# Gates of the modulation as row sums of transposed weights, and one transfer instead of two in the shuttle of the activations

## The edit

The gates are now computed as the shifts and scales are: the host passes all of `w_ada` transposed, VectorE sums along its rows into eight columns of `gcol`, one 32 x 32 block transpose turns them into rows (`grow_t`), four small stores put these in HBM (`scr_m`) and one load spreads the row over the 128 partitions. ScalarE and TensorE no longer take part, and the loads of `b_ada` rows go. All nine vectors are made in order, and all are finished before the first branch product. The shuttle stores and loads both halves of the rows in one transfer each: 1,024 elements a partition. The tables of lags have other values throughout.

```diff
-MODS = (0, 1, 2, 3, 4, 6, 7, 5, 8)
...
-LAG = {("attn", "sums"): 5, ("attn_a", "wait"): 25, ("attn_as", "round"): 12, ("attn_as", "wait"): 5,
...
+LAG = {("attn", "sums"): 5, ("attn_a", "wait"): 24, ("attn_as", "round"): 0, ("attn_as", "wait"): 2,
...
-ADA = {"attn": 0, "ffn1": 4, "ffn2": 8, "merged": 8, "mix": 11, "mixT": 0, "mlp": 4, "u_ffn1": 4, "u_ffn2": 5,
-       "u_mlp": 3, "y": 7, "yb": 5}
-LO = {"attn": 3, "begin": 2, "ffn1": 3, "ffn2": 0, "merged": 0, "mix": 3, "mixT": 3, "mlp": 1, "u_ffn1": 0,
-      "u_ffn2": 4, "u_mlp": 0, "y": 0, "yb": 2}
+ADA = {"attn": 0, "ffn1": 4, "ffn2": 23, "merged": 0, "mix": 8, "mixT": 0, "mlp": 4, "u_ffn1": 4, "u_ffn2": 0,
+       "u_mlp": 3, "y": 8, "yb": 19}
+LO = {"attn": 3, "begin": 5, "ffn1": 2, "ffn2": 5, "merged": 0, "mix": 3, "mixT": 3, "mlp": 0, "u_ffn1": 0,
+      "u_ffn2": 1, "u_mlp": 0, "y": 0, "yb": 0}
...
-    land_m = Ring([sb(f"land_m{i}", [128, 512], c=sY) for i in range(4)])
+    land_m = Ring([sb(f"land_m{i}", [128, 1024], c=sY) for i in range(2)])
...
-    sG = ExitStack()
-    gates_lo = [sb(f"gate_lo{i}", [128, D], f32r, c=sG) for i in range(2)]
-    rows_hi = [sb(f"row_hi{i}", [128, 512], f32r, c=sG) for i in range(3)]
-    sG.close()
...
+    blocked = sb("blocked", [128, 1024], c=sS)
...
+    gcol, grow_t = sb("gcol", [128, 32]), sb("grow_t", [128, 32])
...
+    scrM = nc.dram_tensor("scr_m", (3, D), f32, kind="Internal").ap()
...
-    scrU = nc.dram_tensor("scr_u", (4, 128, 512), f32, kind="Internal").ap()
+    scrU = nc.dram_tensor("scr_u", (2, 128, 1024), f32, kind="Internal").ap()
...
-    ADAS = [(m, i) for m in MODS for i in range(8)]
+    ADAS = [(m, i) for m in range(9) for i in range(8)]
...
             for n, (m, i) in enumerate(ADAS):
-                row = m % 3 == 2
-                while row and i % 4 == 3 and rowr.held.count(None) < 2:
-                    yield
                 araw.drop(n)
                 if n + 2 < len(ADAS):
                     araw.take(n + 2)
-                if row and i % 4 == 3:
-                    rowr.take("ada", n)
-                    rowr.take("ada", n, "hi")
                 seg("ada")
+                if i == 7:
+                    done.add(("ada", m))
                 yield
-                if row and i % 4 == 3:
+                if m % 3 == 2 and i == 7:
                     seg("ada")
                     yield
-                    misc.take("ada", n)
                     seg("ada")
-                    misc.drop("ada", n)
-                    rowr.drop("ada", n, "hi")
-                    rowr.drop("ada", n)
-                if i == 7:
-                    done.add(("ada", m))
-                if row and i % 4 == 3:
                     yield
...
         def shuttle(name, kind):
             land = land_of(name)
-            for t in range(2):
-                while None not in sqr.held or None not in land.held:
-                    yield 1
+            while any(sqr.held) or None not in land.held:
+                yield 1
+            land.take(name)
+            for t in range(2):
                 sqr.take(name, t)
-                land.take(name, t)
             seg(name)
             natural_end(name)
             for t in range(2):
...
             seg(name)
             yield lag(kind, "lower", 1)
             seg(name)
-            for t in range(2):
-                land.drop(name, t)
+            land.drop(name)
...
-            ada_until(last_gate)
+            if g == 0:
+                ada_until(3)
+            order.append(("gate_row", g))
             residual(f"{m}o", stage, then, gate=True)
...
-                ada_until(7)
...
+        for _ in at["ada"]:
+            pass
...
-        ada_until(5)
+        order.append(("gate_row", 1))
...
-        return land_of(name).buf(name, t)[:, 0:n * 128].rearrange("p (a c j) -> p a c j", a=4, j=32)
+        return land_of(name).buf(name)[:, 0:n * 256].rearrange("p (a t c j) -> p t a c j", a=4, t=2, j=32)[:, t]
...
-                    bank, c = misc.buf("ada", n), i // 4 * 512
-                    one = ones[:, 0:128].bitcast(f32r)
-                    pe.wait_ge(*misc.free("ada", n))
-                    pe.wait_ge(*ada_hi(n))
-                    pe.wait_ge(*ada_lo(n))
-                    pe.e.matmul(bank[:, :], one, rows_hi[rowr.at("ada", n, "hi")][:, :], start=True, stop=False)
-                    pe.e.matmul(bank[:, :], one, gates_lo[m // 3 % 2][:, c:c + 512], start=False, stop=True).then_inc(
-                        ada_sum.up(n), 1)
-                    rowr.give(ada_sum(n), "ada", n, "hi")
...
-                    act.wait_ge(*ada_acc(n))
-                    act.wait_ge(*rowr.free("ada", n, "hi"))
-                    act.e.activation(rows_hi[rowr.at("ada", n, "hi")][:, :], gates[m // 3 % 2][:, c:c + 512],
-                                     ACT.Copy).then_inc(ada_hi.up(n), 1)
...
-                dve.wait_ge(*mod({"mix": 2, "ffn2": 5, "end": 8}[stage], 7))
+                dve.wait_ge(*ld_gate(g if stage != "end" else 2))
...
-                buf = araw.buf(n)
+                w, g = araw.buf(n)[:, :, :].rearrange("p k n -> p (k n)"), m // 3 * 8
+                to = gcol[:, g + i:g + i + 1] if m % 3 == 2 else modc[:, 8 * m + i:8 * m + i + 1]
                 dve.wait_ge(*ld_ada[araw.at(n)](n))
                 dve.wait_ge(*c_silu())
-                if m % 3 < 2:
-                    dve.wait_ge(*ld_c())
-                    w = buf[:, :, :].rearrange("p k n -> p (k n)")
-                    v.tensor_tensor_reduce(out=w, in0=w, in1=crow[:, :], scale=1.0, scalar=col("bada", 8 * m + i),
-                                           op0=MUL, op1=ADD, accum_out=modc[:, 8 * m + i:8 * m + i + 1]).then_inc(
-                                               mod.up(m, i), 1)
-                    araw.give(mod(m, i), n)
+                dve.wait_ge(*ld_c())
+                dve.wait_ge(*made_ident("gcol"))
+                v.tensor_tensor_reduce(out=w, in0=w, in1=crow[:, :], scale=1.0, scalar=col("bada", 8 * m + i), op0=MUL,
+                                       op1=ADD, accum_out=to).then_inc(mod.up(m, i), 1)
+                araw.give(mod(m, i), n)
+                yield
+                if m % 3 == 2 and i == 7:
+                    dve.wait_ge(*mod(m, i))
+                    if m != 5:
+                        step(v.tensor_scalar(gcol[:, g:g + 8], gcol[:, g:g + 8], 0.5, None, MUL))
+                        dve.wait_ge(*dve_step.now())
+                    if m > 2:
+                        dve.wait_ge(*st_mod(m - 3, 3))
+                    v.transpose(grow_t[:, :], gcol[:, :]).then_inc(gate_turned.up(m), 1)
                     yield
-                    continue
-                g, c = m // 3 % 2, i // 4 * 512
-                acc = gates[g][:, c:c + 512]
-                for k in range(2):
-                    kt = 2 * (i % 4) + k
-                    if kt == 0:
-                        if m == 8:
-                            dve.wait_ge(*gated("mix", 1, 1))
-                        r = v.tensor_scalar(acc, buf[:, k, :], cs[:, 0:1], None, MUL)
-                    else:
-                        dve.wait_ge(*ada_acc.now())
-                        r = v.scalar_tensor_tensor(acc, buf[:, k, :], cs[:, kt:kt + 1], acc, MUL, ADD)
-                    r.then_inc(ada_acc.up(n) if k else ada_acc.up(), 1)
-                araw.give(ada_acc.now(), n)
-                yield
-                if i % 4 == 3:
-                    dve.wait_ge(*ada_hi(n))
-                    v.tensor_tensor(gates_lo[g][:, c:c + 512], acc, rows_hi[rowr.at("ada", n, "hi")][:, :].bitcast(f32),
-                                    SUB).then_inc(ada_lo.up(n), 1)
                     yield
-                    bank = misc.buf("ada", n)
-                    dve.wait_ge(*ada_sum(n))
-                    dve.wait_ge(*ld_row[rowr.at("ada", n)]("ada", n))
-                    r = v.tensor_tensor(acc, bank[:, :], rowr.buf("ada", n)[:, :], ADD)
-                    if m == 5:
-                        r.then_inc(mod.up(m, i), 1)
-                        misc.give(mod(m, i), "ada", n)
-                        rowr.give(mod(m, i), "ada", n)
-                    else:
-                        step(r)
-                        misc.give(dve_step.now(), "ada", n)
-                        rowr.give(dve_step.now(), "ada", n)
-                        dve.wait_ge(*dve_step.now())
-                        v.tensor_scalar(acc, acc, 0.5, None, MUL).then_inc(mod.up(m, i), 1)
-                    yield
 
         def swaps(name, ready, n):
             for t in range(2):
                 dve.wait_ge(*ready(name, t))
-                dve.wait_ge(*sqr.free(name, t))
-                v.transpose(sqr.buf(name, t)[:, 0:n], nat.buf(name, t)[:, 0:n]).then_inc(swapped.up(name, t), 1)
+                for s in range(2):
+                    dve.wait_ge(*sqr.free(name, s))
+                v.transpose(blocked[:, 0:2 * n].rearrange("p (b t x) -> p t b x", b=4, t=2)[:, t],
```

(170 more changed lines are left out.)

## What the kernel has to compute

```python
# first block
u = jnp.square(jax.nn.relu(rmsnorm(x, mlp_norm_g) @ w_up))
x = x + u @ w_down
# second block
mod = jax.nn.silu(c) @ w_ada + b_ada                       # 1024 x 9216 weights
sh1, sc1, g1, sh2, sc2, g2, sh3, sc3, g3 = split(mod, 9)
u = rms_norm(x, ffn1_norm_g) * (1 + sc1) + sh1
x = x + 0.5 * g1 * swiglu(u, ffn1_w_in, ffn1_w_out)
u = rms_norm(x, mix_norm_g) * (1 + sc2) + sh2
...                                                        # mLSTM and forgetting attention give merged
x = x + g2 * (merged @ w_out)
u = rms_norm(x, ffn2_norm_g) * (1 + sc3) + sh3
x = x + 0.5 * g3 * swiglu(u, ffn2_w_in, ffn2_w_out)
```

## Baseline

| | |
|---|---|
| time, median of 3 runs | 970.97 us (970.56 to 972.23) |
| profiled execution, its own time | 974.65 us |
| span of the profile | 973.1 us |
| TensorE matmul busy | 949.0 us (98%) |
| VectorE busy | 725.0 us (75%) |
| ScalarE busy | 524.2 us (54%) |
| DMA moved | 236.11 MB, mean 243 GB/s |
| granted TensorE clock, mean | 0.993 |

### One profiled run, no edit

The page is one execution under the profiler, slowest core; times in us unless marked ns, Lnnn a source line. Parts: engine busy times, 40 slices in busy tenths (PEclk is TensorE's granted clock), DMA queues, the critical chain, the costliest instruction groups (busy, mean ns, idle before and its releaser), DMA issues.

```text
span 973.1 us, 12407 instructions
## 1 busy us (share of the span) xinstructions
PE 949.0 (98%) x4462; PEld 779.6 (80%) x4462; DVE 725.0 (75%) x1087; ACT 524.2 (54%) x803; POOL 56.3 (6%) x62
## 2 busy tenths in 40 slices
PE   8989999998899999999999999999999989999998
PEld 7868788886787888888888888877888878888886
DVE  6877688887876888877769988677667867666653
ACT  7575665454435555543576565367465575544431
POOL 2501000000000000000000113011000000000000
PEclk9999999999899999999999999999999999999999
DMA  9741669999985799999836856956645738877761
GB/s 342 229 162 50 211 204 337 325 347 326 317 300 199 258 340 340 343 339 328 290 126 215 288 188 184 296 192 205 195 152 183 245 102 281 272 239 239 243 206 65
DMA packets 137002, 236.11 MB, mean 243 GB/s; under 512 B 11570, under 2 KB 37834, under 8 KB 136686
## 3 DMA queue, kind: packets, MB, share of 16 engines
q1 hardware_dynamic: 136798, 235.06, 72.3%
q10 hardware_dynamic: 144, 0.27, 0.1%
HBM read 224.25 MB, written 12.09 MB: 243 GB/s over the span
## 4 chain that ended last, share of the span: by engine, by line
PE 79%; DMA 9%; DVE 7%; ACT 3%; issue 2%; POOL 0%; SPq 0%; DVEq 0%; ACTq 0%; POOLq 0%
PE ps L1260 24%; PE ps L1265 24%; PE ps L1264 24%; DVE wlo L1947 2%; DMA raw<-in_w_up 2%; DMA scr_u<-sq 2%; DMA araw<-in_w_ada 2%; PE ps L1400 2%; ACT whi L1554 1%; DMA raw<-in_w_in 1%; PE ps L1313 1%; PE ps L1355 1%; DMA raw<-in_w_down 1%; PE ps L1381 1%; DMA NF<-scr_g 1%
## 5 line engine op out<-in xcount | busy, mean ns | idle before, releaser
L1554 ACT ACTIVATE whi<-raw 128x1024 fp32r<-128x1024 f32 (+1 forms) x300 | 310.6, 1046 | 291.4 <-PE ps L1265 202.9
L1947 DVE TENSOR_TENSOR wlo<-raw,whi 128x1024 fp32r<-128x1024 f32 (+1 forms) x300 | 358.9, 1210 | 115.7 <-ACT whi L1554 114.4
L1260 PE MATMUL ps<-whi,hTh 128*128 128x512 f32 (+1 forms) x800 | 316.4, 395 | 1.4 <-ACT hTh L1566 1.2
L1264 PE MATMUL ps<-wlo,hTh 128*128 128x512 f32 (+1 forms) x800 | 310.1, 388 | 0.3 <-DVE hTl L1976 0.3
L1265 PE MATMUL ps<-whi,hTl 128*128 128x512 f32 (+1 forms) x800 | 310.1, 388 | 0.0
L1260 PEld LDWEIGHTS ps<-whi,hTh 128*128 128x128 f32 x800 | 150.3, 188 | 33.5 <-issue 2.2
L1265 PEld LDWEIGHTS ps<-whi,hTl 128*128 128x128 f32 x800 | 150.2, 188 | 31.3
L1264 PEld LDWEIGHTS ps<-wlo,hTh 128*128 128x128 f32 x800 | 150.4, 188 | 29.4 <-DVE wlo L1947 0.5
L2566 POOL TENSOR_TENSOR stat<-stat,mhalf 128x8 f32<-128x8 f32 (+3 forms) x29 | 36.6, 1274 | 585.4 <-DVE stat L1963 478.2
L1260 PE MATMUL ps<-whi,uh_ffn 128*128 128x512 f32 x176 | 68.6, 390 | 0.0
L1265 PE MATMUL ps<-whi,ul_ffn 128*128 128x512 f32 x176 | 68.5, 389 | 0.0
(11 more groups left out here) (257 smaller groups left out, 1059.4 us busy)
## 6 DMA issues: line engine op xcount, KB each, us to landing
raw<-in_ffn_w_in SPq DMA_DIRECT2D x80, 512.0 KB, 4.9
raw<-in_w_mix SPq DMA_DIRECT2D x64, 512.0 KB, 4.6
araw<-in_w_mod SPq DMA_DIRECT2D x48, 512.0 KB, 6.0
raw<-in_ffn_w_out SPq DMA_DIRECT2D x44, 512.0 KB, 4.9
raw<-in_w_up SPq DMA_DIRECT2D x32, 512.0 KB, 6.3
raw<-in_w_down SPq DMA_DIRECT2D x32, 512.0 KB, 6.6
araw<-in_w_ada SPq DMA_DIRECT2D x24, 512.0 KB, 5.3
scr_u<-sq SPq DMA_DIRECT2D x36, 256.0 KB, 6.0
```

The costliest lines, as they stand in the source:

```text
L1260: pe.e.matmul(o, ah, h[:, j, :], start=s0, stop=False, skip_group_check=True)
L1264: pe.e.matmul(o, ah, l[:, j, :], start=False, stop=False, skip_group_check=True)
L1554: act.e.activation(uflat(whi, u), uflat(raw, u), ACT.Copy).then_inc(hi.up(u), 1)
L1947: v.tensor_tensor(uflat(wlo, u), uflat(raw, u), uflat(whi, u).bitcast(f32), SUB).then_inc(lo_dve.up(u), 1)
```

## Measured

New time over old: 0.9866, so faster.

The changed kernel takes 958.03 us (median, 957.62 to 958.57) against 970.82 us: 12.8 us less, ratio 0.9866 with a 95% interval of 0.9849 to 0.9883. The profiled execution has a span of 957.1 us, against 973.1 us. That is 16.0 us apart, since the profiled execution of the kernel before was one of its longer ones (974.65 us); so a difference between stages of these two traces can be off by about 3 us.

What follows compares the result with a forecast made beforehand. The prediction took TensorE to bound the kernel, with transfers bounding the first block's down projection. Matmuls 2.6 us, gate wait 2.7 and clock 1.8 made 7.1 us; 2 more gave 9 us in total, so 962 us, range 956 to 969.

Steps and rivals of the forecast that it cites:

- Step one: Whole kernel: TensorE, busy through nearly all of the span, bounds it; 9.1 us are lost in 240 to 260 us.
- Step two: First block's down projection: transfers bound it, share 1.00 in 240 to 250 us; TensorE waits 4.1 us for weights.
- Step three: 240 to 260 us: the exposed wait on the gate goes, 2.7 us, and half of 3.7 us of low clock, 1.8 us.
- Step four: TensorE: the twelve 512-column matmuls of the gate sums go, at 0.22 us each, 2.6 us.
- Step five: First block's down projection: larger shuttle and gate-weight pieces and a shorter VectorE queue take 2 us off the wait for weights.
- The strongest rival: Redrawn lags make weights late in stages without waits; two gaps give back 18 us, for 980 us; slower had 0.09.

## Looking back

### Why the prediction's time held and its reasons did not

The time forecast was 962 us, with 956 to 969 us as the range; 958.03 us was measured, and faster was right. The sum behind it was not, and that the time fell into the range is luck: most of the gain came from a place that the sum had counted only as a risk.

The main cause of the 12.8 us is the place of one kind of transfer in SyncE's list. In the up projection of the first block the hidden activations go to HBM and come back. Before, the load back stood close behind the store, with only one load of weights and one of modulation weights between them. SyncE, which issues its transfers in order, stood there until the store had landed: 41.8 us of waits in 130 to 300 us, with no weights issued meanwhile. The transfers ran at 335 GB/s in 150 to 210 us, the buffers of weights ran empty (ScalarE waited 21.0 us for the down projection's weights in 225 to 262 us), and in the down projection TensorE waited 6.8 us and its granted clock fell to 0.50 in 252 to 254 us, the lower of its two levels. Why the rate is low in just those stretches is not shown beyond this: in the last microseconds of such a hole it is about 400 GB/s, and it is lower before it and behind it. With only the two lags changed (numbers of half units of TensorE's work between one step of a job and the next) that move this load behind four loads of weights and two of modulation weights, and the order of every other engine as it was, the kernel before took 961.84 us against 972.51 us (ratio 0.9895), at 388 GB/s. That is 10.2 of the 12.8 us. Put back in the changed kernel, the two numbers cost 7.5 us. So their share is 7.5 to 10.2 us; it depends on what else is changed.

- Step one, that TensorE bounds the kernel and loses its time near 240 to 260 us: right. There were 9.1 us to be had there, and in the traces the down projection became 12.1 us shorter.
- Step two, that a DMA share of 1.00 means that the transfers are at their limit: wrong. This is where the reasoning failed. With the same transfers and only the load back moved, the rate in 150 to 210 us went from 335 GB/s at a share of 0.98 to 388 GB/s at 1.05. In 240 to 250 us, at the share of 1.00 on which the step rested, 375 GB/s were moved before; with the new gates and the merged shuttle under the old tables it was 412 GB/s at 1.04. The issuer's waits tell what was wrong: in the trace of the kernel before, the second largest of SyncE's waits is the load back waiting for the store, 62.9 us over the whole span.
- Step three, 2.7 us for the gate's exposed wait and 1.8 us for its share of the low clock, both put down to the new gates: right that these can be had, wrong that the new gates are what brings them here. With the old gates and their matmuls left in and only the two lags changed, that wait is gone and the clock is full. VectorE reached the gate late because the weights and the modulation weights came late; the wait hung on the starved loads. The new gates remove it too, and even with the loads late: added to the merged shuttle, with the old tables, they made the down projection 4.0 us shorter (93.9 us against 97.9 us). But the stretch behind it became 6.2 us longer, with a gap of 4.4 us in the second block's attention, a term that the sum did not have. New gates and new shuttle with the old tables took 972.14 us against 973.66 us, 0.15% in all. So the two remedies for one loss overlap, and their gains do not add.
- Step four, 2.6 us for twelve matmuls of 0.22 us: the matmuls are gone, but what that gave was not isolated. What the changed kernel has over the kernel before with the two lags alone is 0.29%, 2.8 us (0.9866 against 0.9895, intervals that overlap). By the traces it gains 1.1 us in the down projection, where four of these matmuls were, and 3.0 us behind it, where eight were and where the other lags act as well, and it reaches the down projection 1.7 us later. How these divide stays open.
- Step five, 2 us for larger pieces and a shorter queue on VectorE: the merged shuttle alone gave a ratio of 0.9978, which is 2.1 us of 970.8, but a gain of it inside the changed kernel does not show: the changed kernel with the two smaller transfers put back took 958.33 us against 973.66 us (ratio 0.9847), no slower than with one. VectorE's transposes of the hidden activations cost the same, 24.9 us before and 24.8 us after. The 2 us had no row behind them.
- The strongest rival, that the redrawn lags cost gaps and lead to 980 us: the wrong sign. The tables were thought of as a risk alone. Most of the gain lay in them, in 2 of the 192 numbers of LAG, and a reader could have seen it: a load that depends on a store stood 1 half unit behind it, a half unit is 6 matmuls or about 1.3 us, and the store took 6.0 us to land, in the middle of all of them (8.4 us in 130 to 300 us).

The Trainium skill says, on the page "DMA: Bandwidth & Descriptors", section "Two DMAs through the same engine are not ordered", that a transfer which depends on another must be held by the issuing engine's wait on the first one's completion semaphore. The kernel does that before and after; the traces add its price where the wait is reached too early, 41.8 us of the issuer's time in 170 us. The Trainium skill gives, in the section "Specifications" of the page "DMA: Bandwidth & Descriptors", about 358 GB/s as the limit of HBM for one core, which is half of what a stack gives to its two cores. Taken as a bound for this kernel, it would make 335 GB/s look close to full; the 384 and 388 GB/s in these traces, with one core at work, stand above it, and the measurement decides.

### What to carry to other kernels

Where one engine issues all transfers, read its own waits first: a wait on a transfer's landing, and not on a free buffer, holds up every load behind it. Here it was enough to move the dependent load back in the list until its store had landed, since its data were not read sooner; to issue it from another engine was not tried. Don't read a DMA share near 1 as a saturated memory; compare GB/s between stages and ask whether the issuer stands at a wait. And when a change redraws a table of positions, compare the order of each engine's list before the sum is made, since a wait that one part of the change seems to remove may be the symptom of another cause.

### What the runs showed of the hardware

The rate of one core's transfers reached 388 GB/s over 60 us at a DMA share of 1.05, and 412 GB/s over 10 us at 1.04, while 335 GB/s were seen over 60 us at a share of 0.98 with the same sizes: the share, which counts the time that packets are under way, did not tell what could still be moved. The same stores of 256 KB took 8.4 us to land (median, 130 to 300 us) in the kernel before, and 6.4 us with the load back moved. Where two stores of 256 KB that each write four separate runs of HBM took the place of one store of 512 KB, and the load back came in pieces of 512 bytes, the issuer waited up to 4.8 us at a place where it had not waited in 130 to 300 us, and the kernel took 996.08 us against 958.03 us for the changed kernel (973.66 and 970.82 us for the kernel before beside them). After a wait of 2.7 us TensorE's granted clock was 0.53 in 244 to 246 us, near the lower of its two levels.
